# The second token tile's scatter moved into the gate-up products of a mixture-of-experts loop

## The chip, the cores and the metric

One core of one Trainium2 chip runs the whole kernel. The metric is the device time of one execution in microseconds (us); lower is better.

## The reference, cut to what matters

One transformer block on 256 tokens of width 1024, all in float32: a modulated norm, two attention branches, an output product, and a mixture of experts. Only the last part matters here. 32 experts, four per token, each with a gate-up matrix (1024 x 2048) and a down matrix (1024 x 1024):

```python
def expert_block(args):
    xb, e = args
    hgu = xb @ w_gate_up[e] + b_gate_up[e]
    gate, up = jnp.split(hgu, 2, axis=-1)
    gate = jnp.minimum(gate, SWIGLU_LIMIT)
    up = jnp.clip(up, -SWIGLU_LIMIT, SWIGLU_LIMIT)
    act = (up + 1.0) * (gate * jax.nn.sigmoid(SWIGLU_ALPHA * gate))
    return act @ w_down[e] + b_down[e]
...
out = jax.ops.segment_sum(ys * pw[:, None].astype(ys.dtype), ptok, num_segments=N + 1)[:N]
```

The rows of an expert's result are added, each with its weight, into the rows of the tokens that chose it.

## The kernel before, in words

The kernel is written engine by engine, with semaphores by hand; nothing reorders it. After the attention part comes one loop (line 1518 on TensorE, with its counterparts on ScalarE and VectorE) over *blocks*: a block is one expert with up to 64 of its tokens. An expert with more than 64 tokens takes two blocks in a row on the same weights. With these inputs there are 36 blocks for 32 experts.

A block on TensorE, in program order:

1. The **gate-up products** (line 1531), eight units `k` = 0 to 7. Unit `k` multiplies the gathered tokens `xg` with `gu_slot[k]` into the two banks `gu_bank`. The array is split by columns: two products of 64 output rows each stand side by side. Behind unit 0 come the bias products (line 1538).
2. The **gather** (line 1545): twelve bf16 products that pick the next block's tokens into `x_bank`.
3. `scatter(0)` (the helper's line 1497): it adds the *preceding* block's result `ysb`, weighed by `selwT`, into the sums of the first token tile. A scatter is two products with 64 input rows and 128 output rows each; here the array is split by rows. The sums lie in `sum_bank[t]`, two banks for each token tile `t`.
4. Transposes of the block's weights `selw` (line 1555), of the activations `act_t` (line 1559, into `a_bank`), and of the gathered tokens `gx` (line 1473, into `x_bank`).
5. `scatter(1)`: the same for the second token tile; it signals `sc_full`.
6. A wait for `actT_out`, then the **down products** (line 1569), eight steps `f` over the four `dn_slot`, split by columns again, into `a_bank`.

ScalarE, in the same loop: the sigmoid (line 719), the copy of `gx` (721), the copy `actT` of the transposed activations (723, signals `actT_out`), the copy `xg` (725), and the copy `selwT` (728), which waits for `sc_full`, since both scatters read the old `selwT`. VectorE clamps and multiplies, and writes `ysb` (line 1135, signals `y_out`) when the down products are done.

Weights come from memory in units of 2 MB. SyncE issues the transfers (line 373) into three buffers `landing`; GpSimd copies each unit in two copies (line 503) to `gu_slot` or `dn_slot`, six units and twelve copies an expert. A copy waits until its unit has landed and until TensorE has released the slot (`gu_used[k]`, `dn_used[i]`; for `gu_slot[7]` the first gather product signals it). A release counts only from an expert's last block. A new transfer waits until the unit that lay in its buffer has been copied out.

A record in the profile is half of a float32 product: TensorE takes such a product in two passes. Two records side by side on the two halves of the array count as a pair.

Of the kernel before, what the change touches and what calls it, by code (L numbers as in the profile page):

```python
# [70 lines left out]
def hybrid_block(nc, x, c, w_ada, b_ada, norm1_g, w_in, w_gate_lr, b_gate, gla_norm_g, w_branch_a, w_branch_b, w_out,  # L71
                 norm2_g, router_w, router_b, w_gate_up, b_gate_up, w_down, b_down, final_g, out):
    _, T, D = x.shape
    TT, KT = T // P, D // P
    H = D // P
# [26 lines left out]
    with ExitStack() as ctx:  # L102
# [6 lines left out]
        def sem(name):  # L109
            return ctx.enter_context(nc.semaphore(name))  # L110
# [70 lines left out]
        def small(name, shape, dt=F32):  # L181
# [131 lines left out]
        actT_full, actT_out, y_full, y_out, sc_full = (  # L313
            sem(n) for n in ("actT_full", "actT_out", "y_full", "y_out", "sc_full"))
# [42 lines left out]
        def _(sp):  # L357
# [34 lines left out]
            for j in range(8):  # L392
                user = [last for n, (_, _, last) in enumerate(PIECES) if n % NP2 == j // 2][-1]
                wait_read(sp, user)
                load_expert_piece(0, j)
# [760 lines left out]
        def _(pe):  # L1156
# [279 lines left out]
            for t in range(TT):  # L1436
# [4 lines left out]
                for r in range(2):  # L1441
                    wait_out(pe, f"hh{2 * t + r}")
                    for q in range(4):
                        k = 4 * r + q
# [25 lines left out]
            def gather_transposes(into):  # L1470

                for j in range(4):
                    ins = nc.tensor.transpose(into[:, j * P:(j + 1) * P],  # L1473
                                              gx[:].rearrange("p (m i r) -> p m r i", m=2, r=2)[:, j // 2, j % 2, :], ident[:])
                ins.then_inc(gxT_full, 1)
# [18 lines left out]
            def scatter(t, last=False):  # L1494

                for q in range(2):
                    ins = M(sum_bank[t][q][:], selwT[64 * q:64 * q + 64, t * P:(t + 1) * P], ysb[64 * q:64 * q + 64, :],  # L1497
                            start=False, stop=last)
                return ins
# [18 lines left out]
            with pe.Fori(0, nb) as g:  # L1518
                g1_ = pe.snap(g + 1)
                g2_ = pe.snap(g + 2)  # L1520
                landed = pe.value_load(table_w[0:1, ds(g, 1)], min_val=16, max_val=16 * E)

                pe.wait_ge(xg_out, g1_)
                pe.wait_ge(esel_ready, g1_)
                pe.wait_ge(selw_out, g1_)
                for k in range(KT):
                    pe.wait_ge(gu_in[k], landed)
                    for u in range(2):
                        for q in range(2):
                            cols_ = slice(1024 * u + 512 * q, 1024 * u + 512 * q + 512)  # L1530
                            ins = M(gu_bank[u][64 * q:64 * q + 64, :], xg[:, k % 4, 64 * (k // 4):64 * (k // 4) + 64],  # L1531
                                    gu_slot[k][:, cols_], start=(k == 0), stop=(k == KT - 1))
                    ins.then_inc(gu_used[k] if k < KT - 1 else gu_full, 1)
                    if k == 0:
                        for u in range(2):
                            for q in range(2):
                                cols_ = slice(1024 * u + 512 * q, 1024 * u + 512 * q + 512)
                                M(gu_bank[u][64 * q:64 * q + 64, :], esel[:], bias3[:, cols_], start=False, stop=False)

                pe.wait_ge(part_ready, 3 * TT)  # L1540
                pe.wait_ge(sel_ready, g2_)
                sources = [(t, i) for t in range(TT) for i in range(3)]
                for t, i in sources:
                    for q in range(2):
                        ins = M(x_bank[64 * q:64 * q + 64, :], pick[:, t, :], part[i][:, t, 512 * q:512 * q + 512],  # L1545
                                start=(t == 0 and i == 0), stop=(t == TT - 1 and i == 2))
                        if t == 0 and i == 0 and q == 0:
                            ins.then_inc(gu_used[KT - 1], 1)
                ins.then_inc(gath_full, 1)
                pe.wait_ge(y_out, g1_)  # L1550
                scatter(0)
                pe.wait_ge(gs_ready, g1_)
                pe.wait_ge(selw_ready, g1_)
                for t in range(TT):
                    ins = nc.tensor.transpose(gu_bank[0][:, t * P:(t + 1) * P], selw[:, t, :, :].rearrange("p a s -> p (a s)"), ident[:])
                ins.then_inc(selwT_full, 1)
                pe.wait_ge(act_ready, g1_)
                for j in range(4):
                    ins = nc.tensor.transpose(a_bank[:, j * P:(j + 1) * P], act_t[:].rearrange("p (m r) -> p r m", r=4)[:, j, :], ident[:])  # L1559
                ins.then_inc(actT_full, 1)  # L1560
                pe.wait_ge(gx_out, g2_)
                gather_transposes(x_bank)
                scatter(1).then_inc(sc_full, 1)
                pe.wait_ge(actT_out, g1_)
                for f in range(KT):
                    if f % 2 == 0:
                        pe.wait_ge(dn_in[f // 2], landed)
                    for q in range(2):
                        ins = M(a_bank[64 * q:64 * q + 64, :], actT[:, f % 4, 64 * (f // 4):64 * (f // 4) + 64],  # L1569
                                dn_slot[f // 2][:, f % 2, 512 * q:512 * q + 512], start=(f == 0), stop=(f == KT - 1))  # L1570
                    if f % 2 == 1:
                        ins.then_inc(dn_used[f // 2] if f < KT - 1 else y_full, 1)
# [30 lines left out]
```

## Time and profile before

| | |
|---|---|
| Median of 3 runs | 1407.03 us (1405.56 to 1408.17) |
| The profiled execution | 1406.08 us |
| Its span | 1404.4 us, so 1.7 us lie around it |
| TensorE busy | 1348.0 us (96%) |
| GpSimd busy | 709.1 us (50%) |
| Moved by DMA | 485.87 MB, mean 346 GB/s |
| Granted TensorE clock, mean | 0.988 |

The loop over blocks takes the time from about 421 to 1393 us. A busy share of 96% does not say that TensorE sets the pace everywhere. The page's slices show stretches with 427 to 429 GB/s and stretches with 220 to 350, and the chain of waits goes partly through TensorE and partly through the landing of weights. Which of the two it is has to be read for each stretch.

### The profile page before, as it was taken

The page shows a single profiled execution, that of the slowest core. Times are in us where ns is not written, and L with a number is a line of the kernel's source. Part 1 is how long each engine was busy: PE and PEld are TensorE (multiplying, and loading weights), DVE is VectorE, ACT ScalarE, POOL GpSimd, SP SyncE. Part 2 cuts the span into 40 slices and gives each one's busy share as a digit, 9 for nine tenths or more (in the row PEclk, how much of TensorE's full clock was granted, in tenths as well). Part 3 has the DMA queues.
Part 4 walks back from the last instruction along what each step waited for, and adds up shares of the span by engine and source line. Part 5 has one row for each costly group of instructions (what it writes and reads, how often), then busy time and mean ns, then how long its engine had stood idle before and what let it go on. Part 6 is the DMA issues. An engine that isn't in the chain of part 4 may idle for free.

```text
span 1404.4 us, 17038 instructions
## 1 busy us (share of the span) xinstructions
PE 1348.0 (96%) x6424; PEld 619.6 (44%) x6425; DVE 399.0 (28%) x751; ACT 236.9 (17%) x404; POOL 709.1 (50%) x413
## 2 busy tenths in 40 slices
PE   5999999999989999999999999999999999899996
PEld 2888445888643333333333333333333332233332
DVE  2150014565664213322232231123322211111112
ACT  2320024210022111111211211111211211111112
POOL 0000000000015427777587777777777777777774
PEclk9999999999979999999999999999999999999998
DMA  9743533599678658999799999999999999999995
GB/s 351 256 166 120 176 123 120 197 349 364 220 270 342 246 249 336 427 429 429 321 429 429 428 428 429 427 403 429 429 429 428 428 427 429 429 427 429 428 429 231
DMA packets 70913, 485.87 MB, mean 346 GB/s; under 512 B 7254, under 2 KB 7418, under 8 KB 45450
## 3 DMA queue, kind: packets, MB, share of 16 engines
q1 hardware_dynamic: 69490, 480.56, 83.5%
q0 software_dynamic: 1056, 3.93, 1.0%
q10 hardware_dynamic: 344, 1.07, 0.2%
q8 instruction: 15, 0.25, 0.1%
q14 instruction: 8, 0.07, 0.0%
HBM read 483.44 MB, written 2.10 MB: 346 GB/s over the span
## 4 chain that ended last, share of the span: by engine, by line
PE 50%; DMA 44%; POOL 1%; issue 1%; DVE 1%; SPq 1%; ACT 1%; POOLq 0%; DVEq 0%; ACTq 0%
DMA landing<-in_w_gate_up 29%; PE bank L1195 15%; DMA landing<-in_w_down 14%; PE bank L1531 12%; PE bank L1569 6%; PE bank L1204 6%; PE bank L1497 2%; PE bank L1430 2%; DMA piece<-in_w_ada 1%; PE bank L1545 1%; POOL dn_slot L503 1%; SPq L379 1%; PE bank L1559 0%; PE bank L1473 0%; PE bank L1409 0%
## 5 line engine op out<-in xcount | busy, mean ns | idle before, releaser
L503 POOL COPY gu_slot<-landing 128x2048 f32<-128x2048 f32 x248 | 462.9, 1896 | 208.3 <-issue 116.6
L1531 PE MATMUL bank<-gu_slot,xg 128*64 128x512 f32 x2304 | 518.8, 596 | 24.4 <-POOL gu_slot L503 24.2
L1531 PEld LDWEIGHTS bank<-gu_slot,xg 128*64 128x64 f32 x2304 | 159.5, 137 | 356.9 <-issue 273.4
L503 POOL COPY dn_slot<-landing 128x2048 f32<-128x2048 f32 x124 | 231.1, 1894 | 76.5 <-issue 56.5
L1569 PE MATMUL bank<-dn_slot,actT 128*64 128x512 f32 x1152 | 255.1, 595 | 0.0
L1569 PEld LDWEIGHTS bank<-dn_slot,actT 128*64 128x64 f32 x1152 | 79.5, 137 | 171.2 <-issue 171.2
L1195 PE MATMUL bank<-hT,piece 128*128 128x256 f32 x704 | 153.4, 380 | 0.0
L1126 DVE TENSOR_SCALAR bank<-bank 128x512 f32<-128x512 f32 x36 | 25.2, 700 | 417.7 <-PE bank L1531 417.7
L719 ACT ACTIVATE sig<-bank 128x512 f32<-128x512 f32 x36 | 21.5, 597 | 724.7 <-PE bank L1531 724.7
L1195 PEld LDWEIGHTS bank<-hT,piece 128*128 128x128 f32 x704 | 133.5, 190 | 19.0 <-issue 1.1
L1135 DVE TENSOR_TENSOR ysb<-bank,gt2q 128x512 f32<-128x512 f32 x36 | 24.9, 692 | 265.6 <-PE bank L1569 265.6
L1497 PE MATMUL bank<-ysb,selwT 64*128 64x512 f32 x296 | 83.3, 640 | 0.0
L1204 PE MATMUL bank<-piece,hT 128*128 128x512 f32 x192 | 83.2, 593 | 0.0
L459 POOL TENSOR_SCALAR_AFFINE_SELECT AT<-AT 64x512 f32<-64x512 f32 x2 | 1.3, 656 | 123.3 <-ACT AT L521 123.2
L463 POOL DMA_DIRECT2D sc2g<-in_norm_g x1 | 0.7, 727 | 122.3 <-PE bank L1363 122.3
L1204 PEld LDWEIGHTS bank<-piece,hT 128*128 128x128 f32 x192 | 36.4, 190 | 44.4 <-issue 44.3
L1545 PE MATMUL bank<-part,pick 128*64 128x512 bf16 x432 | 52.7, 379 | 0.0
L1093 DVE TENSOR_SCALAR pick<-iota,slot_id 128x64 bf16<-128x64 f32 x72 | 49.0, 724 | 5.4 <-DVE iota L1122 0.2
L719 ACT ACT_TABLE_LOAD x36 | 46.2, 1283 | 0.6
L986 DVE SCALAR_TENSOR_TENSOR modq<-piece,csig,modq 128x512 f32<-128x512 f32 x56 | 42.1, 752 | 2.0
L1545 PEld LDWEIGHTS bank<-part,pick 128*64 128x64 bf16 x432 | 25.1, 110 | 35.9 <-issue 21.6
L475 POOL IOTA steps<- 128x4 f32 x1 | 0.1, 139 | 77.9 <-DVE sc2g L939 77.9
(292 smaller groups left out, 904.1 us busy)
## 6 DMA issues: line engine op xcount, KB each, us to landing
landing<-in_w_gate_up SPq DMA_DIRECT2D x124, 2048.0 KB, 10.7
landing<-in_w_down SPq DMA_DIRECT2D x62, 2048.0 KB, 10.7
piece<-in_w_in SPq DMA_DIRECT2D x17, 2048.0 KB, 8.6
piece<-in_w_ada SPq DMA_DIRECT2D x12, 2048.0 KB, 13.0
gu_slot<-in_w_gate_up SPq DMA_DIRECT2D x8, 1024.0 KB, 7.2
piece<-in_w_branch_a SPq DMA_DIRECT2D x2, 2048.0 KB, 9.2
dn_slot<-in_w_down SPq DMA_DIRECT2D x4, 1024.0 KB, 11.2
piece<-in_w_branch_b SPq DMA_DIRECT2D x2, 2048.0 KB, 8.5
```

The costliest lines, as they stand in the source:

```text
L503: nc.gpsimd.tensor_copy(place, landing[j // 2 % 3][:, j % 2, :]).then_inc(there, 16)
L719: A(sig[:], gu_bank[0][:], ACT.Sigmoid, scale=ALPHA).then_inc(sig_ready, 1)
L986: chain(V.scalar_tensor_tensor(dst[:], w[:, k, :], csig[:, k:k + 1], dst[:], ALU.mult, ALU.add), modq_ready if k == KT - 1 else None)
L1093: ins = V.tensor_scalar(pick[:, t, :], iota[:], slot_id[:, t, ds(e, 1)], None, ALU.is_equal)
L1126: V.tensor_scalar(gu_bank[1][:], gu_bank[1][:], LIMIT + 1.0, 1.0 - LIMIT, ALU.min, ALU.max).then_inc(ucl_ready, 1)
L1195: ins = M(ps[:, f * T:(f + 1) * T], w[:, k, a:a + P], src[:, k, :], start=(k == 0), stop=(k == KT - 1))
L1204: ins = M(ps[:], src[:, k, t * P:(t + 1) * P], w[:, k, :], start=(k == 0), stop=(k == KT - 1))
L1430: ins = M(ps[:], mergedT[:, k, t * P:(t + 1) * P], w[:, k, :], start=(k == 0), stop=(k == KT - 1))
L1497: ins = M(sum_bank[t][q][:], selwT[64 * q:64 * q + 64, t * P:(t + 1) * P], ysb[64 * q:64 * q + 64, :], start=False, stop=last)
L1531: ins = M(gu_bank[u][64 * q:64 * q + 64, :], xg[:, k % 4, 64 * (k // 4):64 * (k // 4) + 64], gu_slot[k][:, cols_], start=(k == 0), stop=(k ...
L1545: ins = M(x_bank[64 * q:64 * q + 64, :], pick[:, t, :], part[i][:, t, 512 * q:512 * q + 512], start=(t == 0 and i == 0), stop=(t == TT - 1 ...
L1569: ins = M(a_bank[64 * q:64 * q + 64, :], actT[:, f % 4, 64 * (f // 4):64 * (f // 4) + 64], dn_slot[f // 2][:, f % 2, 512 * q:512 * q + 512 ...
```

## The change

`scatter(1)` leaves its place between the `gx` transposes and the down products. It now stands in the gate-up products, behind unit 5 (the sixth), with the wait for `y_out` ahead of it. `sc_full` is signalled by `scatter(0)`, which is now the later of the two.

```diff
@@ gate-up products, in the loop over k
                     ins.then_inc(gu_used[k] if k < KT - 1 else gu_full, 1)
+                    if k == 5:
+                        pe.wait_ge(y_out, g1_)
+                        scatter(1)
                     if k == 0:
@@ behind the gather
                 ins.then_inc(gath_full, 1)
-                pe.wait_ge(y_out, g1_)
-                scatter(0)
+                scatter(0).then_inc(sc_full, 1)
                 pe.wait_ge(gs_ready, g1_)
@@ ahead of the down products
                 gather_transposes(x_bank)
-                scatter(1).then_inc(sc_full, 1)
                 pe.wait_ge(actT_out, g1_)
```

TensorE, the last units of the gate-up products, before (`gu_slot_57` is unit 4, `gu_slot_60` unit 7; `x4` counts the four products of a unit):

```order
L1531 MATMUL bank<-gu_slot_57,xg 64x512 x4
L1531 MATMUL bank<-gu_slot_58,xg 64x512 x4
L1531 MATMUL bank<-gu_slot_59,xg 64x512 x4
L1531 MATMUL bank<-gu_slot_60,xg 64x512 x4
L1541 REGISTER_ALU
L1545 MATMUL bank<-part_197,pick 64x512 x2
```

and with the change:

```order
L1531 MATMUL bank<-gu_slot_57,xg 64x512 x4
L1531 MATMUL bank<-gu_slot_58,xg 64x512 x4
L1497 MATMUL bank<-ysb,selwT 128x512 x2
L1531 MATMUL bank<-gu_slot_59,xg 64x512 x4
L1531 MATMUL bank<-gu_slot_60,xg 64x512 x4
```

The two products of the scatter (128 output rows) stand between units of products with 64 output rows.

TensorE, from the first scatter to the down products, before:

```order
L1497 MATMUL bank<-ysb,selwT 128x512 x2
L1555 MATMUL bank<-ident,selw 128x128 x2
L1559 MATMUL bank<-ident,act_t 128x128 x4
L1473 MATMUL bank<-ident,gx 128x128 x4
L1497 MATMUL bank<-ysb,selwT 128x512 x2
L1569 MATMUL bank<-dn_slot_61,actT 64x512 x4
```

and with the change:

```order
L1497 MATMUL bank<-ysb,selwT 128x512 x2
L1557 MATMUL bank<-ident,selw 128x128 x2
L1561 MATMUL bank<-ident,act_t 128x128 x4
L1473 MATMUL bank<-ident,gx 128x128 x4
L1570 MATMUL bank<-dn_slot_61,actT 64x512 x4
```

Nothing stands any more between the `gx` transposes and the down products. The instructions of ScalarE, VectorE, GpSimd and SyncE in the loop are the same, in the same order.

## Rows read from the trace of the kernel before

**Rows 1.** The page, its parts 1 and 4: busy time, and the chain by engine.

```profile
PE 1348.0 (96%) x6424; PEld 619.6 (44%) x6425; DVE 399.0 (28%) x751; ACT 236.9 (17%) x404; POOL 709.1 (50%) x413
...
PE 50%; DMA 44%; POOL 1%; issue 1%; DVE 1%; SPq 1%; ACT 1%; POOLq 0%; DVEq 0%; ACTq 0%
```

**Rows 2.** Stretches: length, busy time of each engine, clock, DMA share, GB/s.

```profile
421.26:703.00 281.74, 281.74 (x1408) 103.95 (x1410) 81.28 (x113) 49.13 (x72) 171.87 (x92) 0.99 0.83 347
703.00:903.60 200.60, 198.19 (x986) 71.19 (x982) 51.72 (x74) 27.62 (x42) 154.82 (x84) 1.00 1.01 429
...
947.70:1375.70 428.00, 406.23 (x1988) 140.57 (x1984) 83.10 (x152) 59.19 (x90) 326.49 (x176) 1.00 1.01 428
```

**Rows 3.** The chain of waits in order of time: start, length, what.

```profile
526.58 1.72 PE bank L1531 x8
528.73 12.02 PE bank L1531 x56
540.75 1.29 PE bank L1545 x12
...
544.43 1.06 PE bank L1497 x4
...
552.51 1.72 PE bank L1531 x8
```

**Rows 4.** The timeline, same block: start, length to the last end, engine, what.

```profile
526.63 0.69 DVE L1135 TENSOR_TENSOR ysb<-bank,gt2q 128x512 f32<-128x512 f32 x1 [8.19 <-PE bank L1569]
...
540.58 1.46 PE L1545 MATMUL bank<-part,pick 128*64 128x512 bf16 x12
...
541.97 1.13 PE L1497 MATMUL bank<-ysb,selwT 64*128 64x512 f32 x4
...
543.03 0.44 PE L1555 MATMUL bank<-ident,selw 128*128 128x128 f32 x2
...
543.99 0.60 ACT L723 ACTIVATE actT<-bank 128x512 f32<-128x512 f32 x1 [1.31 <-PE bank L1559]
...
544.36 1.13 PE L1497 MATMUL bank<-ysb,selwT 64*128 64x512 f32 x4
...
545.42 7.09 PE L1569 MATMUL bank<-dn_slot,actT 128*64 128x512 f32 x32
...
552.34 1.89 PE L1531 MATMUL bank<-gu_slot,xg 128*64 128x512 f32 x8
```

**Rows 5.** The timeline ahead of the loop: TensorE waits for a copy by ScalarE.

```profile
415.88 0.60 ACT L703 ACTIVATE gx<-bank 128x512 f32<-128x512 f32 x1 [6.31 <-PE bank L1466]
...
416.52 1.13 PE L1473 MATMUL bank<-ident,gx 128*128 128x128 f32 x4 [0.70 <-ACT gx L703]
```

**Rows 6.** The timeline of GpSimd around 700 us.

```profile
696.11 3.73 POOL L503 COPY gu_slot<-landing 128x2048 f32<-128x2048 f32 x2 [0.69 <-DMA landing<-in_w_gate_up]
703.09 7.40 POOL L503 COPY dn_slot<-landing 128x2048 f32<-128x2048 f32 x4 [3.25 <-PE bank L1569]
```

**Rows 7.** The chain of waits at the same place.

```profile
701.05 1.89 PE bank L1569 x8
...
710.65 8.78 DMA landing<-in_w_gate_up
```

**Rows 8.** The timeline of TensorE, 863 to 908 us.

```profile
863.46 1.89 PE L1531 MATMUL bank<-gu_slot,xg 128*64 128x512 f32 x8
...
903.62 3.77 PE L1531 MATMUL bank<-gu_slot,xg 128*64 128x512 f32 x16 [1.12 <-POOL gu_slot L503]
907.22 1.47 PE L1545 MATMUL bank<-part,pick 128*64 128x512 bf16 x12
```

**Rows 9.** The timeline of TensorE in the last block and behind the loop.

```profile
1370.81 3.77 PE L1531 MATMUL bank<-gu_slot,xg 128*64 128x512 f32 x16 [1.12 <-POOL gu_slot L503]
1375.70 3.77 PE L1531 MATMUL bank<-gu_slot,xg 128*64 128x512 f32 x16 [1.12 <-POOL gu_slot L503]
...
1392.24 1.99 PE L1497 MATMUL bank<-ysb,selwT 64*128 64x512 f32 x8
```

## The prediction

> **What bounds the kernel now.** I began with the page: TensorE is busy for 96% of the span, but the chain that ended last is 50% TensorE and 44% DMA [rows 1]. So no single engine sets the end, and the stretches must be told apart. The table by stretches does that [rows 2]. From 421 to 703 us TensorE has no idle time at all (281.74 of 281.74 us) while the DMA moves only 347 GB/s: this stretch runs at TensorE's pace. From 703 to 903.6 us, and from 947.7 to 1375.7 us, the DMA moves 428 to 429 GB/s, and TensorE idles for 2.4 and for 21.8 us: the weights set the pace. In between lie two blocks of TensorE's again.
>
> The chain of waits shows one block at TensorE's pace: it starts at 526.58 and the next at 552.51, so a block takes 25.93 us [rows 3]. From 421.26 to 703 us there are eleven: ten whole ones and the eleventh up to its first down slot. That slot's release starts GpSimd's copies at 703.09, and their end starts the transfer at 710.65, with which the DMA comes back to its full rate [rows 6, 7]. Whatever TensorE loses or gains in these eleven blocks moves everything behind them.
>
> **What the scatter costs in its new place.** The reader should look for what surrounds a change of shape in TensorE's stream. Inside the gate-up run 56 records, 28 pairs, take 12.02 us, 0.429 us a pair [rows 3]. That run holds seven waits on semaphores that cost nothing, so the added wait for `y_out`, met since 527.3 us [rows 4], is put at nothing too. The bare scatter is two pairs. The pair of scatters behind the loop bounds it: eight records take 1.99 us and four take 1.13, so without a change of shape one more costs 0.86 [rows 4, 9]. In the loop it costs more, in three pieces [rows 4]:
> - Ahead of it 0.10: the gather's six pairs start at 540.58 and take 1.29 [rows 3], to 541.87; the scatter starts at 541.97.
> - Itself, up to the next operation's start: 543.03 - 541.97 = 1.06. In the place that it leaves it also takes 1.06 (545.42 - 544.36).
> - Behind it 0.05: the down products start at 545.42, and 16 pairs of 0.429 end at 552.29; the next unit starts at 552.34.
>
> I add 0.10 + 1.06 + 0.05 = **1.21 us** for each block. The lower bound is 0.86. The upper one is 1.36, with the 0.15 on its two sides doubled, since no row shows this change of shape inside a run of units. I take 1.21, because the gather ahead and the down products behind have the very shape of the gate-up units.
>
> Here a rule of the Trainium skill speaks for a cheaper scatter. "TensorE: Matmul & The Clock Gate", Part 3, the mechanism, says that the queue pulls a weight load ahead of running products when it goes to the background weight buffer or to other rows. By it the scatter would cost little over its two pairs and the sum would be the first rival's; the gaps above speak against it. "TensorEngine Tiling (Array Packing)", Key Properties, says that changing the tiling mode drains the engine. By it the change is dear: it puts two mode changes into a run that had none, which is how I read the gaps.
>
> **What its old place gives back.** The scatter stood in the time in which ScalarE copies `actT`, which the down products need. The copy starts at 543.99 and takes 0.60 [rows 4]. TensorE takes up 0.05 later: ahead of the loop ScalarE's copy ends at 416.48, and TensorE goes on at 416.52 [rows 5]. So the down products can start at 544.64 in place of 545.42: **0.78 us** come back, not 1.06 or more. The cover is gone, and some 0.3 us of idle time stands in its place. The bounds are 0.70 and 0.83, for a hand-over of 0.13 or of nothing. The copy can't come earlier, since the transposes ahead of it are where they were.
>
> **Who waits for what is moved.** The scatter issues no DMA and passes none; SyncE's and GpSimd's lists are the same. `selwT` may be rewritten earlier than before: no loss, no gain. Units 6 and 7 and `gu_full` come 1.21 us later in their block. Behind `gu_full` stand sigmoid, clamp and gather, which all move along with TensorE: nothing more. GpSimd refills slot 6 at 696.11, after a wait for the DMA, not for TensorE [rows 6]. In that block, which starts at 526.58 + 6 x 25.93 = 682.16, unit 6 ends 10.75 + 1.72 = 12.47 us in (the 10.75 is worked out below), at 694.6, and 1.2 us later is still in time. Slot 7 is free some 0.2 us into the gather, near 696.5, and is refilled at 698.0: it, too, is free in time at 697.7, by 0.3 us. So a block of TensorE's pace becomes 1.21 - 0.78 = 0.43 us longer, 26.36 us.
>
> **The sum, against the profiled execution's 1406.08 us.**
> 1. Eleven blocks to the restart of the DMA: 11 x 0.43 = **+4.73 us**.
> 2. From 703 to 903.6 us the weights set the pace, but TensorE only just catches up. The block of 863.46 is the last of seven that ran without a real wait; the next would start at 889.39 and reach its unit 6 after 2.15 + 5 x 1.72 = 10.75 us [rows 3], at 900.14. It starts it at 903.62 [rows 8], so there are 3.48 us of slack. The change uses 7 x 0.43 + 1.21 = 4.22: unit 6 starts 0.74 us late. Unit 7 had waited 0.16 for its copy (3.60 us for both units, not 3.44 [rows 8]), which falls away: 0.58. The block's end gains the 0.78, the next block to its first down slot costs 0.43, and then the DMA restarts again: 0.58 - 0.78 + 0.43 = **+0.23 us**.
> 3. From 947.7 us on TensorE waits in front of units 2, 4 and 6. In the last block unit 4 starts at 1370.81, unit 5 ends near 1374.4 (its copy came late by 0.1), and the scatter would end at 1375.6; unit 6 starts at 1375.70 [rows 9]. The scatter is just hidden there. If it were not, the price is tenths of a microsecond, once. The down products behind it start 0.78 earlier, and the end with them: **-0.78 us**.
>
> In all 4.73 + 0.23 - 0.78 = +4.18 us, 1410.3 us for the profiled execution. The median of the runs shown lies 0.95 above that execution, so I forecast **1411.2 us**, 0.30% slower. About 0.2%, or 2.8 us, is what a measurement of this kernel can tell from no change.
>
> **The rivals**, counted from the median.
> - *The scatter runs at its bare rate* (0.86), since its weights are loaded under the units around it. Then a block costs 0.08 more: 0.88 + (0.08 - 0.78) - 0.78 = -0.6 us, 1406.4. For it: pairs on one shape show no gap. Against it: the three gaps [rows 4]. Together with costs in between (anything below 1.13 stays under +2.8 us), no measurable change: **0.26**.
> - *The change of shape costs more inside a run* (1.36). Then a block costs 0.58: 6.38 in the eleven; 7 x 0.58 + 1.36 - 3.48 - 0.16 = 1.78 late, so 1.78 - 0.78 + 0.58 = 1.58; less 0.78: +7.2 us, 1414.2. For it: each product outside its own shape pays a gap. Against: both gaps have been measured with the same neighbours. **0.15**.
> - *Faster: row-split and column-split products share the array.* The scatter would then cost less than the 0.78 that it gives back. At half its bare price, 0.43, a block gains 0.35: -3.85 - 1.13 - 0.78 = -5.8 us, 1401.3. It decides from a price of 0.68 down. For it: the products of a pair do run side by side. Against it: no row shows two shapes at once, and every change of shape has a gap. **0.04**.
> - *The move is lost in the DMA's slack.* If the restart at 710.65 hung on landings and not on TensorE, only the two ends would gain, 1.56 us, 1405.5. The chain goes through TensorE's first down slot without a wait for the DMA [rows 7], so I give it part of the first rival's share. That the program does not do what it says is ruled out by the order of instructions.
>
> **How the numbers follow.** The forecast has 0.55, and with the dearer case slower has 0.70; no measurable change has 0.26, faster 0.04. Near the forecast 0.01 us of the scatter's price is 0.2 us of time, since eleven blocks, then seven more, carry it. Prices from 1.08 to 1.36 give +2.0 to +7.2 us, 1409.1 to 1414.2. The first rival holds too much to be left out, so the range goes half way to its bare rate, and a little up for the spread of the median: 1407.8 to 1414.4 us.
>
> **What would show it.** Right: blocks before 703 us 26.36 us apart; the first unit-6 record 1.21 us behind the end of unit 5; before the down products a short idle time released by ScalarE, in all 36 blocks; full DMA rate from 715.4 instead of 710.65. Wrong: a period near 26.0 (the scatter is cheap), a gap over 0.15 on a side (it is dearer), or idle time of GpSimd for slots 6 and 7 (the release is late).

## The result, and the profile after

| | Before | With the change |
|---|---|---|
| Median of 8 runs each, side by side | 1406.93 us | 1411.62 us (1410.77 to 1415.53) |
| Ratio | | 1.0028, 95% interval 1.0017 to 1.0039 |
| The profiled execution | 1406.08 us | 1411.92 us |
| Its span | 1404.4 us | 1410.2 us |

The medians lie 4.7 us apart. The ratio stands for 3.9 us, its interval for 2.4 to 5.5 us, so the kernel is slower, by little. The prediction was 1411.2 us.

The page of the change, its parts 1 and 4:

```profile
PE 1356.2 (96%) x6424; PEld 621.3 (44%) x6425; DVE 412.6 (29%) x751; ACT 233.2 (17%) x404; POOL 709.0 (50%) x413
...
PE 64%; DMA 31%; ACT 1%; DVE 1%; issue 1%; POOL 1%; SPq 1%; DVEq 0%; POOLq 0%; ACTq 0%
```

Against [rows 1], TensorE's share of the chain has gone from 50% to 64%: TensorE sets the pace for longer before it catches up with the weights. Busy share alone, 96% in both, shows nothing of this.

The chain of waits of the change, one block at TensorE's pace (start, length, what):

```profile
530.66 1.72 PE bank L1531 x8
...
532.81 8.59 PE bank L1531 x40
541.40 1.06 PE bank L1497 x4
542.46 3.58 PE bank L1531 x16
546.04 1.29 PE bank L1548 x12
...
548.77 0.50 PE bank L1561 x4
...
549.29 0.61 ACT actT L723
549.89 0.04 issue
549.93 7.09 PE bank L1570 x32
557.02 1.72 PE bank L1531 x8
```

A block takes 557.02 - 530.66 = 26.36 us, where it took 25.93 [rows 3]. Two places differ. Behind unit 5 stands the scatter. And the chain now goes through ScalarE: the `gx` transposes have left it, and `actT` stands in it with a 0.04 us hand-over on its far side.

The timeline of the change, the same block:

```profile
541.33 1.13 PE L1497 MATMUL bank<-ysb,selwT 64*128 64x512 f32 x4
542.39 3.65 PE L1531 MATMUL bank<-gu_slot,xg 128*64 128x512 f32 x16
545.87 1.47 PE L1548 MATMUL bank<-part,pick 128*64 128x512 bf16 x12
...
549.93 7.09 PE L1570 MATMUL bank<-dn_slot,actT 128*64 128x512 f32 x32 [0.21 <-ACT actT L723]
```

The scatter takes 1.06 from its start to unit 6's. Unit 6 and 7 are eight pairs, 3.43 us at 0.429; they take 3.48 (545.87 - 542.39), so 0.05 are lost behind the scatter, as behind the one before the down products [rows 4]. Ahead of the down products is idle time released by ScalarE, 0.21 us of the record. The waits of the whole trace count it 36 times, 7.5 us in all, in every block; before, the down products had none.

GpSimd's timeline with the change, around the eleventh and the twentieth block:

```profile
702.68 3.79 POOL L503 COPY gu_slot<-landing 128x2048 f32<-128x2048 f32 x2 [0.58 <-DMA landing<-in_w_gate_up]
710.20 7.40 POOL L503 COPY dn_slot<-landing 128x2048 f32<-128x2048 f32 x4 [3.74 <-PE bank L1570]
```

```profile
939.89 3.81 POOL L503 COPY gu_slot<-landing 128x2048 f32<-128x2048 f32 x2 [0.55 <-PE bank L1531]
947.44 7.40 POOL L503 COPY dn_slot<-landing 128x2048 f32<-128x2048 f32 x4 [3.74 <-PE bank L1570]
```

The first down slot's release in the eleventh block moved from 703.09 [rows 6] to 710.20. That is 7.11 us, but the loop began 2.35 us later in this execution, which leaves 4.76. In the twentieth block slot 6 now waits for TensorE and not for a landing: the scatter ahead of unit 6 has become the later of the two.

The last block with the change (TensorE's timeline):

```profile
1381.15 1.13 PE L1497 MATMUL bank<-ysb,selwT 64*128 64x512 f32 x4
1382.34 3.77 PE L1531 MATMUL bank<-gu_slot,xg 128*64 128x512 f32 x16
...
1390.00 7.09 PE L1570 MATMUL bank<-dn_slot,actT 128*64 128x512 f32 x32 [0.20 <-ACT actT L723]
```

Here unit 6 starts 0.13 after the scatter's 1.06: the scatter is just hidden under the wait for the weights, and the down products come 7.66 us behind unit 6. Before, they stood at

```profile
1384.15 7.09 PE L1569 MATMUL bank<-dn_slot,actT 128*64 128x512 f32 x32
```

which is 8.45 behind unit 6's 1375.70 [rows 9]. The difference, 0.79, is what comes back.

### The profile page after: what moved, and what is told of

It reads as the page before. It is cut to its first block, busy times and chain, and to the rows that moved or that the text cites. A ratio compares the mean times of both kernels' runs of the same rounds, so it can differ in the third digit from the quotient of the medians.

```text
span 1410.2 us, 17038 instructions
## 1 busy us (share of the span) xinstructions
PE 1356.2 (96%) x6424; PEld 621.3 (44%) x6425; DVE 412.6 (29%) x751; ACT 233.2 (17%) x404; POOL 709.0 (50%) x413
## 4 chain that ended last, share of the span: by engine, by line
PE 64%; DMA 31%; ACT 1%; DVE 1%; issue 1%; POOL 1%; SPq 1%; DVEq 0%; POOLq 0%; ACTq 0%
PE bank L1531 20%; DMA landing<-in_w_gate_up 20%; PE bank L1195 15%; PE bank L1570 10%; DMA landing<-in_w_down 10%; PE bank L1204 6%; PE bank L1497 3%; PE bank L1430 2%; PE bank L1548 2%; DMA piece<-in_w_ada 1%; ACT actT L723 1%; PE bank L1561 1%; PE bank L1541 1%; PE bank L1557 1%; SPq L379 1%
## 5 line engine op out<-in xcount | busy, mean ns | idle before, releaser
L1093 DVE TENSOR_SCALAR pick<-iota,slot_id 128x64 bf16<-128x64 f32 x72 | 55.1, 807 | 5.4 <-DVE iota L1122 1.1
L1497 PEld LDWEIGHTS bank<-ysb,selwT 64*128 64x128 f32 x296 | 22.4, 184 | 45.3 <-issue 45.3
L1102 DVE TENSOR_SCALAR selw<-iota,slot_id,wts 128x128 f32<-128x128 f32 x74 | 41.2, 596 | 0.0
## 6 DMA issues: line engine op xcount, KB each, us to landing
landing<-in_w_gate_up SPq DMA_DIRECT2D x124, 2048.0 KB, 10.7
```

The lines of the kernel that those rows point to most:

```text
L1093: ins = V.tensor_scalar(pick[:, t, :], iota[:], slot_id[:, t, ds(e, 1)], None, ALU.is_equal)
L1102: ins = V.tensor_scalar(selw[:, t, :, :], iota[:].unsqueeze(1).to_broadcast([P, 2, SLOTS]), slot_id[:, t, one], wts[:, t, one], ALU.is_equ ...
```

## Why the traces of one kernel differ ahead of the loop

The spans differ by 5.8 us, but the loop's first bias products start at 424.41 us in the trace of before and at 426.76 in that of the change. The change touches nothing ahead of the loop, so both kernels were profiled once more.

> The kernel before once more, for a second profile of it. Theory A (the loop alone carries the change's cost; the 2.35 us by which the loop began later in the profile of the change are the spread of the first weight transfers): the part ahead of the loop differs from the first profile of before by a similar amount, 0.5 to 3 us, and the blocks are 25.93 us apart again. Rival B (the change makes the part ahead of the loop longer): the first bias products of the loop start within 0.5 us of 424.4, as in the first profile.

The loop began at 425.73 us, 1.3 later than in the first profile of the same kernel. The blocks are 25.93 us apart again.

> The change once more, for a second profile. Theory A (the early part differs between executions by when TensorE's clock rises, whatever the kernel): the loop begins at another time than 426.76 us, as the granted clock from 30 to 40 us is above or below 0.63; from the loop's first bias products to the last down products it takes 963.2 us again, within 0.5. Rival B (the change lengthens the early part): the loop begins within 0.3 us of 426.8.

The loop began at 428.97 us, 2.2 later than in the first profile of the change. From its first bias products to the last down products it took 964.32 us, where 963.24 with a margin of 0.5 had been expected. That is a miss of 0.6 beyond the margin. It lies in the first block, which took 1.16 us longer (18.90 from its bias products to its down products, not 17.74). The granted clock says why. The first 2.3 us of the loop in `after_again`, then in the first profile of the change (columns as in [rows 2]):

```profile
428.97:431.27 2.30, 2.30 (x10) 1.00 (x8) 1.44 (x2) 2.20 (x3) 1.90 (x1) 0.50 0.01 4
```

```profile
426.76:429.06 2.30, 2.30 (x16) 1.05 (x14) 1.43 (x2) 2.20 (x3) 1.96 (x1) 1.00 0.00 0
```

In both, TensorE had been busy for 16.8 of the 20 us ahead of these, at 1.2 GHz (0.50 and 0.51). In one the clock is back at 2.4 GHz when the bias products start, in the other only 2.3 us later, and half of 2.3 is the 1.16 lost. The second profile of before has the same low clock there (0.50) and the same loss (18.60, not 17.30).

The early part's stretch from 30 to 40 us (length, busy times, granted clock, DMA share, GB/s) of the first profile of before, then of the change, then of `e3_pair`, below:

```profile
30.00:40.00 10.00, 9.06 (x47) 6.75 (x40) 2.01 (x8) 3.61 (x9) 0.00 (x0) 0.92 1.05 382
```

```profile
30.00:40.00 10.00, 9.19 (x36) 6.76 (x29) 2.04 (x8) 2.68 (x7) 0.00 (x0) 0.63 1.05 384
```

```profile
30.00:40.00 10.00, 9.19 (x30) 6.58 (x23) 2.47 (x9) 2.10 (x5) 0.00 (x0) 0.50 1.05 386
```

DMA and busy time are alike, the clock is not. In all ten profiles it falls to 1.2 GHz between 26.5 and 29.1 us and is back at 2.4 GHz between 30.8 and 40.1 us, while TensorE is busy for 21.9 to 23.6 of the 25 us from 20 to 45 us. In the two with the latest start it falls once more between 55 and 61 us (0.72 over that stretch), after TensorE had been busy without a break from 41 to 55 us. The lower the clock from 30 to 40 us is, the later the loop starts, but for the first two of the ten profiles: 0.96 and 424.69 us, 0.92 and 424.41, 0.71 and 425.73 or 425.36, 0.66 to 0.63 and 426.4 to 426.8, 0.56 and 428.97, 0.50 and 430.10. Rival B is out, and a single profile of this kernel carries some 6 us of such spread. The times have it too: of 32 further runs of the kernel before, seven took 1411.6 to 1413.1 us and the others 1405.6 to 1409.4. So below, stretches of the loop are compared, from one of TensorE's starts to another, and not spans.

| Stretch (us) | Before | Before, again | Change | Change, again | Predicted | Measured |
|---|---|---|---|---|---|---|
| First bias products to the 11th block's down products | 276.57 | 277.87 | 281.34 | 282.50 | +4.73 | +4.77, +4.63 |
| From there to the 20th block's down products | 237.01 | 237.00 | 237.24 | 237.24 | +0.23 | +0.23, +0.24 |
| From there to the last block's down products | 446.16 | 445.94 | 444.67 | 444.58 | -0.78 | -1.49, -1.36 |
| From there to the end | 20.23 | 20.22 | 20.23 | 20.23 | 0 | 0, 0 |

The first profiles are compared with each other, and the second ones. Both pairs give +3.5 us for the loop. The median's 4.7 has that value in its interval; what it holds beyond 3.5 is not told apart from the early part's spread. The third row is the one that missed, by 0.6 to 0.7. The section on the restart accounts for it.

## The two prices, each by itself

**The old place alone.**

```diff
@@ the kernel before, in TensorE's loop
-                scatter(0)
+                scatter(0).then_inc(sc_full, 1)
@@
                 gather_transposes(x_bank)
-                scatter(1).then_inc(sc_full, 1)
                 pe.wait_ge(actT_out, g1_)
```

> The kernel before without the second token tile's scatter in the loop; that tile's sums lack all blocks but the last, so the output is not the reference's. It shows what the old place gives back. Theory A (the down products then wait for ScalarE's copy): a block takes 25.93 - 0.78 = 25.15 us, with some 0.2 us of idle time before the down products in all 36 blocks; eleven blocks, two more and the end gain 0.78 each, 14 x 0.78 = 10.9 us less than before, 1396 us. Rival B (the whole scatter comes back, since the copy is ready in time): 25.93 - 1.06 = 24.87 us a block, no idle time there, 1392 us.

TensorE's timeline of `e1_left_out`:

```profile
599.68 1.89 PE L1531 MATMUL bank<-gu_slot,xg 128*64 128x512 f32 x8
...
617.06 0.64 PE L1473 MATMUL bank<-ident,gx 128*128 128x128 f32 x4
617.91 7.09 PE L1568 MATMUL bank<-dn_slot,actT 128*64 128x512 f32 x32 [0.21 <-ACT actT L723]
624.83 1.89 PE L1531 MATMUL bank<-gu_slot,xg 128*64 128x512 f32 x8
```

A block takes 25.15 us: 0.78 come back and not 1.06, with the same 0.21 of idle time released by ScalarE. The run took 1397.41 us, 1.4 above the 1396 expected. Its stretches say why. Up to the eleventh block's down products it gains 8.57, as worked out (11 x 0.78 = 8.58). Up to the twentieth's it gains 0.85 more, where two blocks' 1.56 had been expected. From there to the last block's (445.96 us) it gains 0.20 against the first profile of before and nothing against the second, where 0.78 had been expected. Both times a gain is lost that by the prediction passes through a first down slot to the DMA; the section on the restart comes back to this.

**The new place alone.**

```diff
@@ the kernel before, in the loop over k
                     ins.then_inc(gu_used[k] if k < KT - 1 else gu_full, 1)
+                    if k == 5:
+                        pe.wait_ge(y_out, g1_)
+                        scatter(1)
```

> The kernel before with the second token tile's scatter in both places, so that tile's sums hold every block twice. It shows the price of the new place alone. Theory A (0.86 of products and 0.35 of gaps at the changes of shape): a block takes 25.93 + 1.21 = 27.14 us; 11 x 1.21 = 13.3, then 7 x 1.21 + 1.21 - 3.64 = 6.0 late, 1.2 for the next block, nothing at the end: 20.6 us more than before, 1427.5 us. Rival B (the new place costs 0.86 or the bare record's 1.06, the rest comes from the old place): 26.79 or 26.99 us a block.

TensorE's timeline of `e2_twice`:

```profile
624.81 1.13 PE L1497 MATMUL bank<-ysb,selwT 64*128 64x512 f32 x4
625.87 3.65 PE L1531 MATMUL bank<-gu_slot,xg 128*64 128x512 f32 x16
...
651.95 1.13 PE L1497 MATMUL bank<-ysb,selwT 64*128 64x512 f32 x4
```

A block takes 651.95 - 624.81 = 27.14 us, the 1.21 of the prediction to the hundredth. So a block of the change is the sum of the two: +1.21 - 0.78. The time, 1427.07 us for 1427.5 expected, agrees in part by luck. Up to the eleventh block's down products the run took 14.36 us more than before and not 13.3, since its first block ran at the lower clock as in `after_again`; behind the twentieth block's (445.27 us) it took 0.89 less, where no difference had been expected.

## Is it the place or the change of shape?

**Both scatters together, behind the gather.** The moved scatter then has one of its own shape ahead of it.

```diff
@@ the kernel before, in TensorE's loop
                 scatter(0)
+                scatter(1).then_inc(sc_full, 1)
                 pe.wait_ge(gs_ready, g1_)
@@
                 gather_transposes(x_bank)
-                scatter(1).then_inc(sc_full, 1)
```

> The two scatters stand directly behind each other, behind the gather, and nothing stands before the down products. It takes the changes of shape away from the moved scatter. Theory A (the gaps belong to the changes of shape): the second scatter costs 0.86, the old place gives back 0.78, a block takes 26.01 us; 14 x 0.08 = 1.1 us more than before, about 1408.0 us, not to be told from it. Rival B (a scatter costs 1.06 to 1.21 wherever it stands, and only the old place hid it): 26.21 to 26.36 us a block, 3 to 5 us slower than before, like the change.

TensorE's timeline of `e3_pair`:

```profile
601.26 1.99 PE L1497 MATMUL bank<-ysb,selwT 64*128 64x512 f32 x8
603.18 0.44 PE L1556 MATMUL bank<-ident,selw 128*128 128x128 f32 x2
...
604.78 7.09 PE L1569 MATMUL bank<-dn_slot,actT 128*64 128x512 f32 x32 [0.21 <-ACT actT L723]
```

The pair takes 603.18 - 601.26 = 1.92, so the second scatter costs 0.86 here, and a block takes 26.01 us. The idle time before the down products is the same as in the change. So theory A holds. What the change pays over this kernel, 0.35 us a block, belongs to the changes of shape around a scatter that stands alone. In time it is 1408.78 us (11 runs) beside 1406.87 (15 runs), ratio 1.0012 with an interval of 0.9997 to 1.0026: the 1.1 us expected can't be told from nothing.

**Behind unit 7 in place of unit 5.**

```diff
@@ the change, in the loop over k
-                    if k == 5:
+                    if k == KT - 1:
```

> The change with the scatter behind unit 7 in place of unit 5. Its neighbours have the same shape (gate-up ahead, gather behind). Theory A (the price is that of the shape's change): 26.36 us a block, as in the change; in the last block it no longer lies under a wait for weights, so from the first down products of the twentieth block to those of the last it takes some 1.2 us more than the change's 444.7. Rival B (a scatter inside the stream of units disturbs their weight loads): less than 26.2 us a block here.

TensorE's timeline of `e4_behind_last_unit`:

```profile
612.84 12.19 PE L1531 MATMUL bank<-gu_slot,xg 128*64 128x512 f32 x56
624.96 1.13 PE L1497 MATMUL bank<-ysb,selwT 64*128 64x512 f32 x4
626.02 1.49 PE L1548 MATMUL bank<-part,pick 128*64 128x512 bf16 x12
```

26.33 us a block, 0.03 under the change. The 28 pairs from 612.84 end at 624.86, and the scatter starts 0.10 later. The place within products of the one shape does not matter. Where the weights set the pace it does: from the twentieth block's down products to the last block's it takes 446.00 us, 1.3 more than the change, since here the scatter no longer lies under the wait for unit 6's weights.

## What the restart of the DMA hangs on

The prediction let every gain and loss of the twentieth block pass through its first down slot to the DMA. `e1_left_out` lost a gain there, and the change lost a loss. A scatter that is added between the transposes and the down products delays the down slot and nothing ahead of it:

```diff
@@ the kernel before, in TensorE's loop
                 gather_transposes(x_bank)
+                scatter(1)
                 scatter(1).then_inc(sc_full, 1)
```

> The kernel before with the second token tile's scatter twice in its old place, so that tile's sums hold every block twice. The extra one has its own shape ahead of it: 0.86, a block takes 26.79 us. It tells how the DMA restarts behind the twentieth block. From the twentieth block's first down products to the last block's, before took 446.0 us (446.16 and 445.94). Theory C (the restart hangs on the slots that the gate-up units and the gather release, not on the first down slot, so that what lies between them in that block is not passed on): the 0.86 of the twentieth block falls out, the 0.86 of the last block comes in, 446.0 us. Rival D, as in the prediction (it hangs on the first down slot): 446.9 us.

TensorE's timeline of `e6_twice_old_place`, the down products of the twentieth block and those of the last:

```profile
953.77 2.80 PE L1570 MATMUL bank<-dn_slot,actT 128*64 128x512 f32 x12
```

```profile
1400.06 2.37 PE L1570 MATMUL bank<-dn_slot,actT 128*64 128x512 f32 x10
```

A block takes 26.79 us, as expected. The stretch takes 446.29 us: 0.13 and 0.35 above the two profiles of before, and 0.6 below D's 446.9. So C holds, but for tenths of a microsecond.

The chain of waits of `e1_left_out` behind the twentieth block shows the leg by name:

```profile
913.60 1.74 PE bank L1531 x8
...
915.49 1.91 POOL gu_slot L503
...
917.58 7.59 DMA landing<-in_w_gate_up
...
925.27 0.64 POOL gu_slot L503
```

The chain leaves TensorE at unit 1 of that block, not at its down products: the copy into the slot that unit 1 released frees a landing buffer, the transfer into it takes 7.59 us, and the copy of what it brought goes on into slot 6. Nothing that TensorE does behind unit 1 in that block stands in this chain.

In the kernel before, the chain goes through the first down slot [rows 7], and the prediction took the transfer at 710.65 for the restart. The DMA's rate shows something else. The eleventh block in the kernel before (columns as in [rows 2]; the last is GB/s):

```profile
685.00:688.26 3.26, 3.26 (x18) 1.12 (x16) 0.97 (x1) 0.00 (x0) 3.00 (x3) 1.00 0.00 0
688.26:692.00 3.74, 3.74 (x20) 1.28 (x18) 0.00 (x0) 0.00 (x0) 3.74 (x3) 1.00 0.78 223
692.00:703.00 11.00, 11.00 (x62) 4.42 (x58) 3.25 (x6) 3.95 (x6) 7.15 (x4) 1.00 1.01 430
703.00:710.65 7.65, 7.65 (x40) 2.67 (x38) 1.80 (x2) 0.00 (x0) 7.40 (x4) 1.00 1.01 430
```

The pause ends at 688.26, with the transfer that follows the copies into the slots of units 0 and 1. The DMA has been at its full rate for 18 us when the transfer at 710.65 is issued; that one only joins the line. The 347 GB/s of the whole stretch [rows 2] hide this.

The twentieth block is the same. For each trace, the transfer that ends the pause there (us):

| | Before | Before, again | Change | Change, again | `e1_left_out` | `e6_twice_old_place` | `e2_twice` |
|---|---|---|---|---|---|---|---|
| Issued ahead of the block's down products by | 12.72 | 12.72 | 13.15 | 13.15 | 11.94 | 13.58 | 13.93 |
| From issue to landing | 7.76 | 7.56 | 7.53 | 7.50 | 7.59 | 7.79 | 7.64 |
| From its landing to the last block's unit 6 | 442.67 | 442.65 | 442.62 | 442.57 | 442.64 | 442.77 | 443.11 |
| From there to the last block's down products | 8.45 | 8.45 | 7.66 | 7.67 | 7.67 | 9.30 | 8.45 |

The third line is the same within 0.10 us in the first five columns (442.54 to 442.66 in the other three kernels): from that landing on the DMA alone sets the time, whatever TensorE does. The first line shows that what a kernel adds or saves between unit 1 and the down products shifts only the down products against it: by 0.43 in the change, by 0.78 in `e1_left_out`, by 0.86 in `e6_twice_old_place`, by 1.21 in `e2_twice`. The last two columns also show where the down slot comes in. The transfer behind its copies took 8.58 and 8.42 us from issue to landing in the two profiles of before, since it stood in line, 7.96 and 7.89 with the change, and 7.80 and 7.76 in these two, as long as the transfer that ends a pause. There the down slot has become the later of the two, and the third line grows, by some 0.1 and 0.5 us.

This accounts for the third row of the table of stretches. The last block gives back 0.79, the twentieth block's own 0.43 is not passed on, and the transfer that ends the pause took 0.23 and 0.06 us less than in the two profiles of before: 1.45 and 1.28 of the 1.49 and 1.36 measured. The eleventh block explains the other gain that `e1_left_out` lost. There the same transfer landed 4.98 us ahead of the down products before and 4.27 in `e1_left_out`, so 0.71 of the 1.56 expected is not passed on, and 0.85 is left.

## A version against the gaps

If gaps and idle time are the cost, both can be cut: the pair of `e3_pair`, and behind it the transposes of the activations first, so that those of `selw` and `gx` cover ScalarE's copy.

```diff
@@ e3_pair, in TensorE's loop
-                pe.wait_ge(selw_ready, g1_)
-                for t in range(TT):
-                    ins = nc.tensor.transpose(gu_bank[0][:, t * P:(t + 1) * P], selw[:, t, :, :].rearrange("p a s -> p (a s)"), ident[:])
-                ins.then_inc(selwT_full, 1)
                 pe.wait_ge(act_ready, g1_)
                 for j in range(4):
                     ins = nc.tensor.transpose(a_bank[:, j * P:(j + 1) * P], act_t[:].rearrange("p (m r) -> p r m", r=4)[:, j, :], ident[:])
                 ins.then_inc(actT_full, 1)
+                pe.wait_ge(selw_ready, g1_)
+                for t in range(TT):
+                    ins = nc.tensor.transpose(gu_bank[0][:, t * P:(t + 1) * P], selw[:, t, :, :].rearrange("p a s -> p (a s)"), ident[:])
+                ins.then_inc(selwT_full, 1)
```

> Both scatters behind each other behind the gather, then the transposes of the activations, then those of selw and gx. Theory A: the pair costs 1.92 where two apart cost 2.12, and the transposes of selw and gx (0.37 + 0.48 = 0.85) now cover ScalarE's copy (0.04 + 0.60 + 0.05 = 0.69), so no idle time is left before the down products: 25.93 - 0.20 = 25.73 us a block; eleven blocks, one more and the end gain 0.20 each, 2.6 us less than before, about 1404.3 us. Rival B (something else waits: the activations are ready only at the pair's end, or the copy is not covered): 25.9 to 26.1 us a block and no gain.

The timeline of `e5_pair_act_first`, TensorE and ScalarE:

```profile
621.15 1.99 PE L1497 MATMUL bank<-ysb,selwT 64*128 64x512 f32 x8
...
623.07 0.75 PE L1556 MATMUL bank<-ident,act_t 128*128 128x128 f32 x4
...
623.66 0.38 PE L1560 MATMUL bank<-ident,selw 128*128 128x128 f32 x2
...
623.86 0.60 ACT L723 ACTIVATE actT<-bank 128x512 f32<-128x512 f32 x1 [2.00 <-PE bank L1556]
623.88 0.64 PE L1473 MATMUL bank<-ident,gx 128*128 128x128 f32 x4
...
624.51 4.08 PE L1569 MATMUL bank<-dn_slot,actT 128*64 128x512 f32 x17
```

25.84 us a block, half of the gain expected. The copy still sets the start of the down products: it ends at 624.46, and they start 0.05 later. I had counted the transposes of the activations at 0.48, as behind other transposes; first behind the scatters they take 0.59 (623.66 - 623.07), and those of `selw` behind them take 0.22 (623.88 - 623.66) and not 0.37, so less of the copy is covered than the 0.85 counted. The time was 1406.55 us (12 runs) beside 1407.95 (17 runs), ratio 0.9991 with an interval of 0.9979 to 1.0003. In the trace it is the shortest period of the kernels that leave nothing out; as a time it is not told from the kernel before.

## Why the prediction was right, and where it missed

- **What bounds the kernel**: borne out in the main. Both partial kernels change the time in proportion to the blocks at TensorE's pace. That TensorE waits in front of units 2, 4 and 6 from 947.7 us on is misread: its 27 waits for weights there lie in the last nine blocks. The DMA runs at its full rate all the while and sets the end, but TensorE, which is late behind the twentieth block, first has to catch up with it.
- **The scatter's price, 1.21**: borne out by `e2_twice` (27.14 us a block). The gaps were read from neighbours of the same shape, and they held inside a run of units. The first rival (0.86, weights loaded under the units around it) and the dearer one (1.36) are out, and so is the one in which two shapes share the array.
- **What the old place gives back, 0.78**: borne out by `e1_left_out` (25.15 us) and by the 0.21 of idle time in all 36 blocks.
- **The eleven blocks, +4.73**: +4.77 and +4.63 measured. **The slack and the two blocks behind it, +0.23**: +0.23 and +0.24. TensorE no longer waited for weights at all before the twentieth block. So all of it is TensorE's own time, and it does not matter for these two terms where in the eleventh block the DMA restarts. The prediction had that place wrong, and that it cost nothing was luck.
- **The end**: the 0.78 came, with the scatter hidden as forecast.
- **The step that failed**: "the next block to its first down slot costs 0.43, and then the DMA restarts again". That the cost reaches the down slot is right, that the DMA restarts from there is not. It restarts with the transfer behind the copies into the slots of units 0 and 1, issued 12.72 us ahead of the down products, and the 0.43 arises behind it. So the 0.43 was not passed on. The same reading stood behind "with which the DMA comes back to its full rate" for 710.65: the DMA moved 430 GB/s from 692 us on, and the sign "full DMA rate from 715.4 instead of 710.65" could not be seen. Without the 0.43 the sum is 4.73 + 0.23 - 0.43 - 0.78 = 3.75, for 3.50 and 3.52 measured. The fourth rival, a move lost in the DMA's slack, held in this small way: for one block's share, not for the kernel.
- **Slots 6 and 7**: they were checked for the eleventh block alone. There the pair of copies took 3.79 and not 3.73, so slot 7 came 0.06 late, where 0.3 to spare had been worked out. In the twentieth block slot 6 waited 0.55 for TensorE, which the prediction had named as a sign of being wrong. It cost nothing that the stretches show, where the landings go on 4.9 us apart.
- **The time**: the loop became 3.5 us longer, where 4.18 was forecast. The median, 1411.62 for 1411.2, agrees better than that, and this is in part luck: the early part's spread has a share in it that these runs don't take apart.

## What to carry to other kernels

An operation that stands in a wait costs what the wait does not cover: before moving it, take the wait's end from the trace (here 0.78 of the scatter's 1.06 came back, the rest is now idle time), and only that is the gain. In its new place it costs its own time and the gaps of each change of array shape around it, so it is cheapest next to products of its own shape (0.86 here, against 1.21). And where two resources take turns as the bound, multiply by the blocks of the one that is touched, and look at each hand-over for which of several releases starts the other. For a DMA that is read from its rate in short stretches. The chain of waits books a transfer from its issue, even where it only stood in line.

## What the runs showed of the hardware that was not expected

- Within each of the ten profiles the blocks at TensorE's pace agree on their period to 0.01 us, while the start of the loop is spread over 424.4 to 430.1 us. What goes with it is the granted clock of TensorE between 30 and 40 us, 0.96 down to 0.50. A first block whose clock came back 2.3 us behind the start of its bias products, and not ahead of them, took 1.16 us longer from there on.
- "TensorEngine Tiling (Array Packing)" of the Trainium skill, Key Properties, says that changing the mode drains the engine. The runs agree in that each change of mode costs time, and give it a size here: a scatter of 0.86 on its own costs 1.21 between products split by columns, whether behind unit 5 or behind unit 7 (1.18 there).
- A 2 MB transfer into a landing buffer took 7.50 to 7.79 us as the first behind a pause. With the DMA at its full rate of 428 to 430 GB/s it took 10.7 us from issue to landing, while the landings followed each other at 4.89 us.
